# One diagonal product per head in the scan of a two-layer hybrid block, with log step sizes in the exponents

## The chip, the cores and the metric

One core of a Trainium2 chip runs the whole program. The metric is the device time of one execution in microseconds (us); a time of the kernel is the median of several executions. Engines are named as the profile names them: PE (TensorE, matmuls; PEld its weight loads), DVE (VectorE), ACT (ScalarE), POOL (GpSimd), SP (SyncE, which issues the DMAs).

## The reference

Two layers of a block over 1024 latent tokens and 256 context tokens of width 1024. Each layer has a mixer with three head groups (window attention, global attention, a bidirectional state-space scan), an output projection and a gated feed-forward part, in float32. The change is in the scan. For each direction, with steps `dt`, decays `a` and chunks of 128 tokens, the reference computes

```python
xd = xs * dt
acum = cumsum(dt * a)                     # within a chunk
seg = acum[l] - acum[s]
lmat = exp(where(causal, seg, -inf))
y_diag = einsum((C_l . B_s) * lmat, xd)   # inside the chunk
y_off = einsum(C_l, h_start) * exp(acum)  # from the state before the chunk
```

for 8 heads of 64, with 2 groups of B and C of state size 128. The backward direction does the same on the reversed sequence with its own `dt` and `a`, and both results are added; then comes a skip term `xs * d_skip` and a product with `silu(z)`.

## The kernel before, in words

The program is a row of stages with a barrier between them: modulation and input projection, norm and rotation, attention, `project_ssd` (projection of the scan's inputs, convolution, step sizes), `scan`, `project_out`, feed-forward. Within a stage each engine has its own instruction queue, written by hand, and semaphores order them; an engine runs its queue strictly in order.

`project_ssd` multiplies 12 blocks of weights on PE (three passes in fp32r each). Beside it DVE works out the step sizes (L1606 to L1624), then the sums of the modulation (`ada.sums`, which wait for ScalarE's `ada.silu`), then the convolution (L1650, L1655); ScalarE takes the projections out of PSUM (L1547), smooths them (L1590) and PE transposes the result (L1521).

`scan` works on chunks of 128 tokens: ten in layer 0 (two of context first), and in layer 1 ten for the states but eight with outputs. First the backward states are made (PE L1795, POOL L1743, DVE L2080 and L2084), with the exponents of the first chunks prepared meanwhile. Then comes the forward loop, one turn per chunk `o`, with these queues:

- PE: `states(o)` (L1853), `offsets(o)` (L1870), `products(o+1)` (L1839), `diagonal(o)` (L1886, L1887), `segments(o+2)` (L1824, L1826).
- ScalarE: `exponents(o+1)` (L1941), `build_steps(o+2)` (L1926, L1929), `squares(o-1)` (L1953).
- VectorE: `state(o)` (L2000, then L2004, which ends the state), `offsets(o)` (L2015, L2017), `gated(o+1)` (L1988), `close(o)` (L2026, L2029, L2032).
- GpSimd: `end_factor(o+1)` (L1751, waits for the state addition L2004), `add_skip(o)` (L1777, waits for L2017), `factors(o+1)` (L1763, L1765, L1768).

The exponents of a chunk are made by matmuls: `sides` holds the running sums of `dt * a` of both directions, each split in a rounded part and a rest; they are transposed into `turned_sides`, from which ScalarE makes `steps` and `picks` (64 rows in use), and `segments` multiplies those into PSUM on top of a mask. ScalarE's exponentials of the two directions go to `e_f` and `e_b`, two sets of each; DVE multiplies both by the products C.B; and `diagonal` multiplies, per head, `e_f` by `xd_f` and `e_b` by `xd_b` into one PSUM tile. `xd_f` and `xd_b` are the inputs times the step sizes, made by GpSimd.

Of the kernel before, what the change touches and what calls it, by code (L numbers as in the profile page):

```python
# [25 lines left out]
ALU = mybir.AluOpType  # L26
# [5 lines left out]
P = 128  # L32
# [82 lines left out]
class Plan:  # L115


    def __init__(self, nc, ctx, arrays):
# [32 lines left out]
            for j, x in enumerate(("dt", "dta", "eac", "cdec", "wde")))  # L151
        self.mixab = at("mix_ab", [P, 4, TT, P], F32, kb=90)
# [1247 lines left out]
def project_ssd(pl, l, last):  # L1400
# [30 lines left out]
    step, acted = pl.sem(f"{tag}_step"), pl.sem(f"{tag}_acted")  # L1431
# [24 lines left out]
    with nc.Block() as block:  # L1456
# [70 lines left out]
        def _(act):  # L1527
# [69 lines left out]
        def _(dve):  # L1597
            done = [0]

            def chain(ins):  # L1600
# [20 lines left out]
                                           in1=dend[:, :, :], op0=ALU.max, op1=ALU.add))  # L1621
            chain(dve.scalar_tensor_tensor(out=dta[:, :, :], in0=dt[:, :, :], scalar=-1.0,
# [38 lines left out]
def scan(pl, l, last):  # L1661
# [9 lines left out]
    ROWS = 8 * CH  # L1671
    steps = [at(f"{tag}_steps{i}", [P, CH, P], F32R, kb=26 + 4 * i) for i in range(2)]
    picks = [at(f"{tag}_picks{i}", [P, 2, P], F32R, kb=68 + i) for i in range(2)]
    sides = at(f"{tag}_sides", [P, TT, 2, 4, CH], F32R, kb=52)
# [9 lines left out]
    e_f, e_b = both("ef", [CH, P], 34, 170), both("eb", [CH, P], 38, 174)  # L1684
    xd_f, xd_b, xfe = both("xdf", [512], 42, 178), both("xdb", [512], 44, 180), both("xfe", [512], 46, 182)
# [23 lines left out]
    names = ("xfe_in", "xd_in", "skip_in", "steps_in", "seg_full", "exp_f", "exp_b", "g_full", "e_done",  # L1709
# [13 lines left out]
    with nc.Block() as block:  # L1723
# [10 lines left out]
        def _(pool):  # L1734
# [19 lines left out]
            def factors(o):  # L1754


                c, y, s = chunk(o), output(o), o % 2
                x = heads(xb[:, c, 0:512])
                if y is None:
                    return  # L1760
                if y >= 2:
                    pool.wait_ge(q["diag_full"], y - 1)
                pool.tensor_tensor(heads(xd_f[s][:, :]), x, per_head(dt, c, FW), ALU.mult) \  # L1763
                    .then_inc(q["xd_in"], 1)
                pool.tensor_tensor(heads(xd_b[s][:, :]), x, per_head(dt, c, BW), ALU.mult) \  # L1765
                    .then_inc(q["xd_in"], 1)
# [12 lines left out]
            factors(0)  # L1779
            for o in range(TT):  # L1780
                if o + 1 < TT:
                    end_factor(o + 1)
                add_skip(o)
                if o + 1 < TT:
                    factors(o + 1)

        @block.tensor
        def _(pe):
# [10 lines left out]
            def turn(r):  # L1799

                if r == 0:
                    pe.wait_ge(q["sides_in"], 4)
                else:
                    pe.wait_ge(q["kept"], r)
                for i, c in enumerate(rounds[r]):
                    tr = pe.transpose(pl.bank(5)[0:ROWS, P * i:P * (i + 1)],
                                      raw(sides[:, c, :, :, :]).rearrange("p a b h -> p (a b h)"), pl.c(IDENT))
                tr.then_inc(q["turned"], 1)

            def segments(o):  # L1810
# [4 lines left out]
                pe.wait_ge(q["steps_in"], y + 1)  # L1815
                if y == 0:
                    pe.wait_ge(q["shut_in"], 3)
                    pe.wait_ge(q["padded"], 4)
# [55 lines left out]
            def diagonal(o):  # L1874
                y, s = output(o), o % 2
                if y is None:
                    return
                pe.wait_ge(q["e_done"], y + 1)
                pe.wait_ge(q["xd_in"], y * 2 + 2)
# [18 lines left out]
            segments(1)  # L1898
            for o in range(TT):
                states(o)  # L1900
                offsets(o)
                products(o + 1)
                diagonal(o)
                segments(o + 2)

        @block.scalar
        def _(act):
# [6 lines left out]
            def build_steps(o):  # L1914
# [4 lines left out]
                if y == 0:  # L1919
                    act.wait_ge(q["folded"], 10)  # L1920
# [7 lines left out]
                for h in range(CH):  # L1928
# [4 lines left out]
            def exponents(o):  # L1933
# [3 lines left out]
                if y >= 2:  # L1937
                    act.wait_ge(q["diag_full"], y - 1)
                for d, (e, done) in enumerate(((e_f, "exp_f"), (e_b, "exp_b"))):
                    act.wait_ge(q["seg_full"], y * 2 + d + 1)  # L1940
                    act.activation(e[o % 2][:, :, :].rearrange("p h l -> p (h l)"),  # L1941
# [15 lines left out]
            for d in range(2):  # L1957
                for i in range(2):
                    act.activation(sides[:, :, i, 2 * d, :], plain(d), ACT.Copy).then_inc(q["sides_hi"], 1)
            keep(0)  # L1960
# [16 lines left out]
        def _(dve):  # L1977
            def gated(o):
                y, s = output(o), o % 2
# [3 lines left out]
                for e, done in ((e_f[s], "exp_f"), (e_b[s], "exp_b")):  # L1983
                    dve.wait_ge(q[done], y + 1)
                    for k in range(GROUPS):
                        half = e[:, 4 * k:4 * k + 4, :]
                        product = pl.bank(4)[:, P * k:P * (k + 1)].unsqueeze(1).broadcast_to([P, 4, P])
                        ins = dve.tensor_tensor(half, half, product, ALU.mult)  # L1988
# [45 lines left out]
            def constants():  # L2034
# [8 lines left out]
                chain(dve.tensor_tensor(fold[:, :], pl.c(IDENT, 32), pl.c(IDENT + 32, 32), ALU.add))  # L2043
                chain(dve.tensor_tensor(fold[:, 0:16], fold[:, 0:16], fold[:, 16:32], ALU.add))
# [6 lines left out]
                chain(dve.tensor_tensor(sign[:, 1:2], upto(47), upto(63), ALU.subtract))  # L2051

            def split_sides():
                for d in range(2):
                    for i in range(2):
                        dve.wait_ge(q["sides_hi"], 2 * d + i + 1)
                        dve.tensor_tensor(sides[:, :, i, 2 * d + 1, :], pl.dtr[:, :, CH * d:CH * (d + 1)],
# [2098 lines left out]
```

## Time and profile before

| | |
|---|---|
| median of 3 runs | 3281.9 us (3279.8 to 3283.09) |
| profiled execution, its own time | 3276.59 us |
| its span, first to last instruction | 3274.8 us |
| mean granted clock of TensorE | 0.982 |
| busy share: PE, DVE, ACT, POOL | 94%, 66%, 36%, 45% |
| scan of layer 0, of layer 1 | about 628 to 740 us, 2330 to 2427 us |

Times in rows are microseconds from the start of the span unless marked ns. A row of the timeline has the start, the time, the engine, the line of the kernel, the operation, and what it writes and reads; behind it in brackets the idle time of the engine just before it and what ended that. Instructions that overlap a little are merged, with their number.

### The profile page before, as it was taken

How to read it: one execution, taken by the hardware profiler on the slowest of the kernel's cores; microseconds unless marked ns; L12 is line 12 of the kernel's file. 1: busy time of each engine (PE TensorE's matmuls, PEld its weight loads, DVE VectorE, ACT ScalarE, POOL GpSimd, SP SyncE). 2: the span in 40 equal slices, each digit the busy share in tenths (PEclk: the TensorE clock that was granted, in tenths of full speed). 3: DMA queues.
4: the chain of work that ended last, by engine and by line, in shares of the span. 5: the costliest groups of instructions: out<-in, count | busy, mean ns of one | idle time of the engine just before them, and what ended most of it. 6: DMA issues, size and time to landing. Idle time of an engine off the chain costs nothing. (4 is left out here: it accounts for less than half of the span.)

```text
span 3274.8 us, 43633 instructions
## 1 busy us (share of the span) xinstructions
PE 3091.9 (94%) x16570; PEld 2625.1 (80%) x16570; DVE 2163.4 (66%) x3294; ACT 1181.9 (36%) x2273; POOL 1483.1 (45%) x1151
## 2 busy tenths in 40 slices
PE   4999989899999999999998999999899999999997
PEld 3798878688778888888886789878787778887886
DVE  8757977685676666645667467947776575555556
ACT  5267742361432222221113347742443323222113
POOL 0544222354434445445555464213454455555665
PEclk9999999999999999999999999999999999999999
DMA  8200042003222433425331200031022222224331
GB/s 330 97 8 1 1 141 71 15 27 129 65 83 71 140 127 126 140 81 206 125 112 49 90 8 1 1 123 33 17 94 78 80 88 78 84 90 155 99 94 65
DMA packets 96175, 280.13 MB, mean 86 GB/s; under 512 B 8416, under 2 KB 21856, under 8 KB 94560
## 3 DMA queue, kind: packets, MB, share of 16 engines
q1 hardware_dynamic: 91264, 257.42, 23.0%
q10 hardware_dynamic: 4704, 19.92, 1.5%
q8 instruction: 132, 2.16, 0.3%
q14 instruction: 75, 0.61, 0.1%
HBM read 224.89 MB, written 52.43 MB: 85 GB/s over the span
## 5 line engine op out<-in xcount | busy, mean ns | idle before, releaser
L3990 DVE SCALAR_TENSOR_TENSOR x_res<-ps,mod,x_res 128x512 f32<-128x512 f32 (+1 forms) x448 | 308.1, 689 | 234.8 <-PE ps L215 233.9
L3395 POOL TENSOR_TENSOR h_a_lo<-f_wraw,h_a_hi 128x512 fp32r<-128x512 f32 x126 | 183.7, 1474 | 390.8 <-ACT h_a_hi L3390 390.8
L213 PE MATMUL ps<-f_ahi,f_whi 128*128 128x512 f32 (+1 forms) x896 | 341.5, 381 | 11.6 <-DVE x_res L3990 8.8
L214 PE MATMUL ps<-f_alo,f_whi 128*128 128x512 f32 (+1 forms) x896 | 328.3, 366 | 0.0
L215 PE MATMUL ps<-f_ahi,f_wlo 128*128 128x512 f32 (+1 forms) x896 | 328.1, 366 | 0.0
L214 PE MATMUL ps<-h_lo,h_a_hi 128*128 128x512 f32 (+1 forms) x720 | 250.1, 347 | 0.0
L213 PEld LDWEIGHTS ps<-f_ahi,f_whi 128*128 128x128 f32 x896 | 169.8, 190 | 51.9 <-DVE x_res L3990 12.5
L213 PE MATMUL ps<-h_hi,whic 128*128 128x512 f32 (+1 forms) x544 | 199.0, 366 | 7.8 <-DVE wloc L466 7.8
L3746 POOL TENSOR_TENSOR f_alo<-f_gated,f_ahi 128x512 fp32r<-128x512 f32 (+1 forms) x95 | 120.2, 1282 | 180.7 <-ACT f_ahi L3936 179.6
L214 PE MATMUL ps<-h_lo,whic 128*128 128x512 f32 (+1 forms) x544 | 196.8, 362 | 0.0
L215 PE MATMUL ps<-h_hi,wloc 128*128 128x512 f32 (+1 forms) x544 | 196.6, 361 | 0.0
L213 PE MATMUL ps<-h_hi,h_a_hi 128*128 128x512 f32 (+1 forms) x576 | 193.8, 337 | 0.6 <-ACT f_gated L3499 0.6
L3936 ACT ACTIVATE f_ahi<-f_gated 128x512 fp32r<-128x512 f32 (+1 forms) x95 | 51.7, 582 | 393.9 <-PE ps L215 376.2
L214 PEld LDWEIGHTS ps<-f_alo,f_whi 128*128 128x128 f32 x896 | 170.0, 190 | 29.7 <-issue 3.4
L215 PE MATMUL ps<-h_hi,h_a_lo 128*128 128x512 f32 (+1 forms) x576 | 193.7, 336 | 0.0
L215 PEld LDWEIGHTS ps<-f_ahi,f_wlo 128*128 128x128 f32 x896 | 169.9, 190 | 27.4
L3518 DVE TENSOR_TENSOR h_u<-h_u,ps 128x512 f32<-128x512 f32 x144 | 95.6, 685 | 141.3 <-PE ps L215 141.2
L1275 DVE TENSOR_REDUCE at_st<-ps 128x1 f32<-128x640 f32 (+2 forms) x144 | 155.0, 1076 | 51.1 <-PE ps L1202 50.6
L3493 ACT ACTIVATE f_gated<-h_a 128x512 f32<-128x512 f32 x36 | 22.8, 632 | 415.6 <-DVE h_a L3518 415.6
L3395 POOL TENSOR_TENSOR h_s_lo<-h_s_sum,h_s_hi 128x512 fp32r<-128x512 f32 x108 | 167.2, 1561 | 10.2 <-ACT h_s_hi L3390 10.2
L213 PE MATMUL ps<-h_t_hi,h_s_hi 128*128 128x512 f32 x432 | 168.3, 390 | 2.5 <-DVE h_u L3518 2.5
L214 PE MATMUL ps<-h_t_lo,h_s_hi 128*128 128x512 f32 x432 | 168.2, 389 | 0.0
(397 smaller groups left out, 8976.7 us busy)
## 6 DMA issues: line engine op xcount, KB each, us to landing
f_wraw<-in_w_ffn SPq DMA_DIRECT2D x130, 512.0 KB, 4.5
ada_w<-in_w_ada SPq DMA_DIRECT2D x56, 512.0 KB, 5.9
h_hi_f<-in_w_ada SPq DMA_DIRECT2D x56, 512.0 KB, 4.1
o_wraw<-in_w_out SPq DMA_DIRECT2D x28, 512.0 KB, 3.6
act_spill<-f_gated SPq DMA_DIRECT2D x20, 640.0 KB, 3.4
f_gated<-act_spill SPq DMA_DIRECT2D x19, 640.0 KB, 5.2
wrawc<-in_w_in SPq DMA_DIRECT2D x22, 512.0 KB, 3.6
x_spill<-x_res ACTq DMA_DIRECT2D x16, 640.0 KB, 5.5
```

The source lines that it names most:

```text
L213: pe.matmul(out, w_hi, h_hi, start=first, stop=False)
L214: pe.matmul(out, w_hi, h_lo, start=False, stop=False)
L215: return pe.matmul(out, w_lo, h_hi, start=False, stop=last)
L1275: dve.tensor_reduce(mx[w.h], w.scores(), AX.X, ALU.max).then_inc(maxed, 1)
L3395: pool.tensor_tensor(self.flat(self.lo[f]), src, raw(self.flat(self.hi[f])), ALU.subtract) \
L3493: act.activation(gated[:, 0:512], self.a[:, :], ACT.Silu).then_inc(self.silued, 1)
L3518: dve.tensor_tensor(out, left[:, :], self.bank(p, bank), ALU.add).then_inc(self.combined, 1)
L3746: pool.tensor_tensor(act_lo[:, f, t0:t0 + tn], act_source(i, f, c), raw(act_hi[:, f, t0:t0 + tn]), ALU.subtract).then_inc(act_in[c], 1)
L3936: act.activation(act_hi[:, f, t0:t0 + tn], act_source(i, f, c), ACT.Copy) \
L3990: dve.scalar_tensor_tensor(out=x, in0=pl.bank(down_bank(i) + d % 2, tn), scalar=pl.mod[:, G2 + n, who:who + 1], in1=x, op0=ALU.mult, op1=A ...
```

## The change

The diagonal product of a chunk becomes one matmul per head. The step sizes move from the right-hand side into the exponents, `dt * exp(s) = exp(s + log dt)`: a logarithm of `dt` is made in `project_ssd`, split like the running sums, and adds a third pair of rows per direction to `sides` (96 rows instead of 64). The two exponentials then share the right-hand side `xb` and can be added before the gating. GpSimd does that addition (`sum_exponents`) and takes over half of the steps' rows (`late_steps`), and no longer makes `xd_f` and `xd_b`. There are three sets of exponentials instead of two, and segments, exponents and steps run one chunk further ahead. Core of the diff:

```diff
@@ project_ssd, ScalarE and VectorE
                 take(at, 0)
                 if at.n == 0:
+                    act.wait_ge(log_in, 1)
+                    act.activation(pl.log_dt[:, :, :], pl.log_dt[:, :, :], ACT.Ln)
                     ada.silu(act)
...
+            dve.tensor_scalar(pl.log_dt[:, :, :], dt[:, :, :], 1.0e-37, None, ALU.max).then_inc(log_in, 1)
@@ scan, GpSimd
                 if y >= 2:
-                    pool.wait_ge(q["diag_full"], y - 1)
-                pool.tensor_tensor(heads(xd_f[s][:, :]), x, per_head(dt, c, FW), ALU.mult)
-                pool.tensor_tensor(heads(xd_b[s][:, :]), x, per_head(dt, c, BW), ALU.mult)
+                    pool.wait_ge(q["y4"], y - 1)
...
+            def late_steps(o):
+                y = output(o)
+                if y is None or y < 2:
+                    return
+                pool.wait_ge(q["seg_full"], 2 * y - 2)
+                pool.wait_ge(q["steps_in"], 2)
+                values = turned_sides[0:4 * CH, P * y:P * (y + 1)].unsqueeze(1).broadcast_to([4 * CH, 4, P])
+                of_head = low[0:4 * CH, 4:CH].unsqueeze(2).broadcast_to([4 * CH, 4, P])
+                pool.tensor_tensor(steps[y % 2][0:4 * CH, 4:CH, :], values, of_head, ALU.mult) \
+                    .then_inc(q["late_steps_in"], 1)
+            def sum_exponents(o):
+                y, s = output(o), o % 3
+                if y is None:
+                    return
+                pool.wait_ge(q["exp_f"], y + 1)
+                pool.wait_ge(q["exp_b"], y + 1)
+                both_ways, backwards = (e[s][:, :, :].rearrange("p h l -> p (h l)") for e in (e_f, e_b))
+                pool.tensor_tensor(both_ways, both_ways, backwards, ALU.add).then_inc(q["e_sum"], 1)
...
             factors(0)
+            late_steps(2)
+            sum_exponents(0)
+            sum_exponents(1)
             for o in range(TT):
                 if o + 1 < TT:
                     end_factor(o + 1)
+                late_steps(o + 3)
+                if o + 2 < TT:
+                    sum_exponents(o + 2)
                 add_skip(o)
                 if o + 1 < TT:
                     factors(o + 1)
@@ scan, TensorE
-                    pe.matmul(out, e_f[s][:, h, :], xd_f[s][:, HD * h:HD * (h + 1)], start=True, stop=False)
-                    mm = pe.matmul(out, e_b[s][:, h, :], xd_b[s][:, HD * h:HD * (h + 1)], start=False,
-                                   stop=True)
+                    mm = pe.matmul(out, e_f[s][:, h, :], xb[:, c, HD * h:HD * (h + 1)], start=True, stop=True)
...
             segments(1)
+            segments(2)
             for o in range(TT):
...
-                segments(o + 2)
+                segments(o + 3)
@@ scan, ScalarE
-                for h in range(CH):
+                for h in range(CH if y < 2 else CH // 2):
                     ins = act.activation(steps[y % 2][0:ROWS, h, :], src, ACT.Identity, ...)
...
+                act.activation(sides[:, :, 2, 2 * d, :], pl.log_dt[:, :, CH * d:CH * (d + 1)], ACT.Copy)
...
             exponents(skipped)
+            build_steps(skipped + 2)
+            exponents(skipped + 1)
             for o in range(TT):
-                if o + 1 > skipped:
-                    exponents(o + 1)
                 if o + 2 > skipped + 1:
-                    build_steps(o + 2)
+                    exponents(o + 2)
+                if o + 3 > skipped + 2:
+                    build_steps(o + 3)
@@ scan, VectorE
-                for e, done in ((e_f[s], "exp_f"), (e_b[s], "exp_b")):
-                    dve.wait_ge(q[done], y + 1)
-                    for k in range(GROUPS):
-                        half = e[:, 4 * k:4 * k + 4, :]
+                dve.wait_ge(q["e_sum"], y + 1)
+                for k in range(GROUPS):
+                    half = e_f[s][:, 4 * k:4 * k + 4, :]
```

Besides these, VectorE gets two more splits of `sides` and three more small operations on the constants of `steps` and `picks` ahead of the scan.

## Rows read from the trace of the kernel before

**Rows 1.** Two stretches: length, busy time of each engine, TensorE's granted clock, DMA.

```profile
core 0: us, PE busy (x) PEld busy (x) DVE busy (x) ACT busy (x) POOL busy (x), PEclk, DMA share, GB/s
642.00:655.00 13.00, 10.13 (x47) 7.83 (x45) 10.28 (x15) 10.29 (x20) 9.88 (x8) 1.00 0.00 0
655.00:729.00 74.00, 73.96 (x484) 66.71 (x485) 64.53 (x93) 51.38 (x125) 43.18 (x41) 1.00 0.11 30
```

**Rows 2.** Timeline of VectorE in the forward loops of both layers.

```profile
665.51 0.69 DVE L2004 TENSOR_TENSOR s_hf<-s_hf,ps 128x512 f32<-128x512 f32 x1
...
679.77 1.57 DVE L2029 TENSOR_TENSOR s_t<-s_t,s_t 128x512 f32<-128x512 f32 x1
...
725.54 0.69 DVE L2004 TENSOR_TENSOR s_hf<-s_hf,ps 128x512 f32<-128x512 f32 x1
...
2369.28 0.69 DVE L2004 TENSOR_TENSOR s_hf<-s_hf,ps 128x512 f32<-128x512 f32 x1
...
2412.12 0.69 DVE L2004 TENSOR_TENSOR s_hf<-s_hf,ps 128x512 f32<-128x512 f32 x1
```

**Rows 3.** Timeline of GpSimd over one turn in layer 0.

```profile
676.50 1.28 POOL L1777 TENSOR_TENSOR s_t<-s_t,s_skip 128x512 f32<-128x512 f32 x1 [0.75 <-DVE s_t L2017]
677.74 1.05 POOL L1763 TENSOR_TENSOR s_xdf<-xb_tok,step_dt 128x512 f32<-128x512 f32 x1
...
679.74 1.05 POOL L1768 TENSOR_TENSOR s_skip<-xb_tok,prm 128x512 f32<-128x512 f32 x1
683.47 1.04 POOL L1751 TENSOR_TENSOR s_xfe<-xb_tok,step_wde 128x512 f32<-128x512 f32 x1 [2.68 <-DVE s_hf L2004]
```

**Rows 4.** One line of VectorE: durations in ns (least, median, most).

```profile
L2026 DVE TENSOR_TENSOR s_t<-s_t,ps x18: 686/686/690, 662.2 to 2422.5; 128x512 f32<-128x512 f32 x18
```

**Rows 5.** Timeline of TensorE: a diagonal begins, segments begin, next states.

```profile
666.80 0.33 PE L1886 MATMUL ps<-s_xdf,s_ef 128*128 128x64 f32 x2
...
670.29 0.48 PE L1824 MATMUL ps<-s_shut,s_ident 128*128 128x512 f32 x1
...
672.22 0.38 PE L1853 MATMUL ps<-s_xfe,xb_tok 128*128 128x256 f32 x1
```

**Rows 6.** Groups by form on GpSimd: number, busy us, mean ns, idle before.

```profile
L3738 POOL TENSOR_TENSOR f_wlo<-f_wraw,f_whi 128x1024 fp32r<-128x1024 f32 x36 | 86.4, 2399 | 2.8
...
L1161 POOL TENSOR_TENSOR at_q_two<-at_qst,small 64x256 fp32r<-64x256 f32 x68 | 41.4, 609 | 254.5 <-PE ps L1202 253.9
```

**Rows 7.** Timeline of VectorE and GpSimd before the loop of layer 0.

```profile
643.20 0.69 DVE L2084 TENSOR_TENSOR s_hb<-s_hb,ps 128x512 f32<-128x512 f32 x1 [2.19 <-PE ps L1795]
...
651.10 1.49 POOL L1763 TENSOR_TENSOR s_xdf<-xb_tok,step_dt 128x512 f32<-128x512 f32 x1
...
656.08 0.69 DVE L1997 COPY s_hf<-ps 128x512 f32<-128x512 f32 x1 [1.29 <-PE ps L1853]
```

**Rows 8.** Timeline of VectorE, the first three states in layer 1.

```profile
2350.93 0.69 DVE L1997 COPY s_hf<-ps 128x512 f32<-128x512 f32 x1
...
2354.54 0.69 DVE L2004 TENSOR_TENSOR s_hf<-s_hf,ps 128x512 f32<-128x512 f32 x1 [2.19 <-PE ps L1853]
...
2359.94 0.69 DVE L2004 TENSOR_TENSOR s_hf<-s_hf,ps 128x512 f32<-128x512 f32 x1
```

**Rows 9.** Timeline of VectorE, the last product of layer 0's scan.

```profile
737.37 0.69 DVE L2032 TENSOR_TENSOR mix_c<-s_t,s_z 128x512 f32<-128x512 f32 x1
```

**Rows 10.** Timeline of ScalarE in layer 0's projection: load of the logarithm's table.

```profile
440.26 1.28 ACT L1536 ACT_TABLE_LOAD   x1
```

**Rows 11.** Timeline of VectorE in the projections of layer 0 and layer 1.

```profile
451.13 1.23 DVE L303 SCALAR_TENSOR_TENSOR ada_product<-ada_w,ada_cond 128x1024 f32<-128x1024 f32 x1 [6.45 <-ACT ada_cond L291]
...
493.71 1.23 DVE L303 SCALAR_TENSOR_TENSOR ada_product<-ada_w,ada_cond 128x1024 f32<-128x1024 f32 x1 [0.69 <-DMA ada_w<-in_w_ada]
...
508.25 1.32 DVE L1650 TENSOR_SCALAR c_u<-c_pad,prm 128x256 f32<-128x256 f32 x3
...
2198.12 0.33 DVE L1630 TENSOR_TENSOR step_wde<-step_dt,c_step 128x160 f32<-128x160 f32 x1 [13.52 <-ACT step_cdec L1559]
```

**Rows 12.** Timeline of TensorE in layer 0's projection.

```profile
517.82 1.10 PE L1521 MATMUL ps<-const,c_u 128*128 128x128 f32 x4 [2.04 <-ACT c_u L1590]
```

More of the change, by code:

```diff
@@ L1430, in project_ssd @@
     av = pl.at(f"{tag}_av", [P, 2 * CH], F32, kb=84)
-    step, acted = pl.sem(f"{tag}_step"), pl.sem(f"{tag}_acted")
+    step, acted, log_in = pl.sem(f"{tag}_step"), pl.sem(f"{tag}_acted"), pl.sem(f"{tag}_log_in")
     sums = (((AFTER, dend, FW), (BEFORE, dend, BW), (UPTO, eac, FW)),
@@ L1683, in scan @@
                                           for s, kb in enumerate((kb0, kb1))]
-    e_f, e_b = both("ef", [CH, P], 34, 170), both("eb", [CH, P], 38, 174)
-    xd_f, xd_b, xfe = both("xdf", [512], 42, 178), both("xdb", [512], 44, 180), both("xfe", [512], 46, 182)
+    e_f, e_b = ([at(f"{tag}_{name}{i}", [P, CH, P], F32, kb=kb) for i, kb in enumerate(kbs)]
+                for name, kbs in (("ef", (34, 170, 42)), ("eb", (38, 174, 178))))
+    xfe = both("xfe", [512], 46, 182)
     hf = [at(f"{tag}_hf{s}", [P, 512], F32, kb=48 + 2 * s) for s in range(2)]
@@ L1815, in segments @@
                 pe.wait_ge(q["steps_in"], y + 1)
+                if y >= 2:
+                    pe.wait_ge(q["late_steps_in"], y - 1)
                 if y == 0:
@@ L1874, in diagonal @@
             def diagonal(o):
-                y, s = output(o), o % 2
+                c, y, s = chunk(o), output(o), o % 3
                 if y is None:
@@ L1959, in _ @@
                     act.activation(sides[:, :, i, 2 * d, :], plain(d), ACT.Copy).then_inc(q["sides_hi"], 1)
+                act.activation(sides[:, :, 2, 2 * d, :], pl.log_dt[:, :, CH * d:CH * (d + 1)], ACT.Copy) \
+                    .then_inc(q["sides_hi"], 1)
             keep(0)
@@ L1978, in gated @@
             def gated(o):
-                y, s = output(o), o % 2
+                y, s = output(o), o % 3
                 if y is None:
@@ L1982, in gated @@
                 dve.wait_ge(q["g_full"], y + 1)
-                for e, done in ((e_f[s], "exp_f"), (e_b[s], "exp_b")):
-                    dve.wait_ge(q[done], y + 1)
-                    for k in range(GROUPS):
-                        half = e[:, 4 * k:4 * k + 4, :]
-                        product = pl.bank(4)[:, P * k:P * (k + 1)].unsqueeze(1).broadcast_to([P, 4, P])
-                        ins = dve.tensor_tensor(half, half, product, ALU.mult)
+                dve.wait_ge(q["e_sum"], y + 1)
+                for k in range(GROUPS):
+                    half = e_f[s][:, 4 * k:4 * k + 4, :]
+                    product = pl.bank(4)[:, P * k:P * (k + 1)].unsqueeze(1).broadcast_to([P, 4, P])
+                    ins = dve.tensor_tensor(half, half, product, ALU.mult)
                 ins.then_inc(q["e_done"], 1)
@@ L2043, in constants @@
                 chain(dve.tensor_tensor(fold[:, :], pl.c(IDENT, 32), pl.c(IDENT + 32, 32), ALU.add))
+                chain(dve.tensor_tensor(fold[:, :], fold[:, :], pl.c(IDENT + 64, 32), ALU.add))
                 chain(dve.tensor_tensor(fold[:, 0:16], fold[:, 0:16], fold[:, 16:32], ALU.add))
@@ L2051, in constants @@
                 chain(dve.tensor_tensor(sign[:, 1:2], upto(47), upto(63), ALU.subtract))
+                for d, (k0, k1) in enumerate(((79, 63), (95, 79))):
+                    chain(dve.scalar_tensor_tensor(out=sign[:, d:d + 1], in0=sign[:, d:d + 1], scalar=upto(k0),
+                                                   in1=upto(k1), op0=ALU.add, op1=ALU.subtract))
             def split_sides():
                 for d in range(2):
-                    for i in range(2):
-                        dve.wait_ge(q["sides_hi"], 2 * d + i + 1)
-                        dve.tensor_tensor(sides[:, :, i, 2 * d + 1, :], pl.dtr[:, :, CH * d:CH * (d + 1)],
+                    for i in range(3):
+                        dve.wait_ge(q["sides_hi"], 3 * d + i + 1)
+                        whole = pl.log_dt if i == 2 else pl.dtr
+                        dve.tensor_tensor(sides[:, :, i, 2 * d + 1, :], whole[:, :, CH * d:CH * (d + 1)],
                                           raw(sides[:, :, i, 2 * d, :]), ALU.subtract).then_inc(q["sides_in"], 1)
```

22 lines of the change are left out of this document (9 added, 13 removed).

## The prediction

> **What bounds the kernel now.** I read the busy shares of the page first (TensorE busy 94% of a span of 3274.8 us) and then only the stretches that the change touches: the two scan stages (628 to 740 and 2330 to 2427 us) and the projection stages ahead of them. The view by stretches shows that in the forward part of the scan (655 to 729 us) TensorE has no free time, 73.96 of 74.00 us, with the clock granted in full, while GpSimd works 43.18 us of it [rows 1]. So the forward loop runs at TensorE's pace. The timeline of VectorE gives that pace: the addition that ends a chunk's state (L2004) starts at 665.51 and at 725.54, seven turns apart, 60.03 us or 8.58 a turn; in layer 1 five turns take 42.84 us [rows 2]. These twelve turns, 102.87 us, are the stretch in which a new pace would count.
>
> The timelines of VectorE and GpSimd side by side show a second thing, on which the forecast rests. GpSimd's last factor (L1768) runs from 679.74 to 680.79 [rows 3]. VectorE's L2029, an addition of two SBUF tiles that takes 0.69 us when left alone, starts at 679.77 and ends at 681.34 [rows 2], which is 0.55 us after GpSimd's instruction ends. It stood still until GpSimd was through. L2026, which takes one operand from PSUM, lasts 686 to 690 ns in all 18 cases although GpSimd is at work beside it [rows 4]. So an operation of VectorE with both operands in SBUF and an instruction of GpSimd exclude each other, and one with a PSUM operand is free. In a turn three operations of VectorE are of the first kind (L2029, L2032, L2000), and they now fall almost wholly into GpSimd's pause.
>
> **The change, part by part.** *TensorE, diagonal.* 32 matmul instructions of a chunk become 16. The 32 take from 666.80 to 670.29, 3.49 us [rows 5], so 1.75 go, and a turn of TensorE alone would be 8.58 - 1.75 = 6.8 us. That gain counts only if nothing else needs longer than 6.8.
>
> *VectorE and ScalarE.* Two of four gating products go (0.69 us each when alone, like L2026 [rows 4]), four of eight step activations go. Both engines had room and get more; no gain by itself.
>
> *GpSimd.* Two factors go, of 1.00 us from start to start (L1763 to L1768 is 2.00 for two [rows 3]). There come `sum_exponents`, 1024 elements a partition with two full operands, and `late_steps`, 512 elements on 32 partitions with one operand repeated. The trace has neither. For the sum the nearest row is L3738, two full operands of 1024 elements, 2.40 us in the mean [rows 6]; below it cannot be shorter than the 512-element addition L1777, 1.24 to the next start [rows 3], above I take twice the 1.49 of a hindered 512 [rows 7], 3.0. I take 2.40, or 2.36 from start to start. For the late steps a bound below would be a price that falls with the partitions; L1161 has half the partitions and half the elements of L1763 and takes 0.61 [rows 6], so the elements count and not the partitions. Bounds 0.3 and 1.24, taken 1.00 as L1763.
>
> A rule of the Trainium skill gives the sum another price. The row shows 2.40 us for 1024 elements with two operands, and 1.27 for 512 (L1777). The page GPSIMD Engine Reference, section Instruction dispatch, puts the floor of a two-input body at about 2.5 cycles per element at 1.2 GHz. By it the sum would be an estimated 2.13 us and the whole forecast some 3 us lower, 3287; by the row it stays at 3290. The row is nearer to what will run, so I keep it.
>
> *The new order on GpSimd's queue* is what decides. In a turn it now runs: end factor (`end_factor`, L1751, which waits for the state addition L2004 just ended), late steps, sum, `add_skip` (L1777), skip factor (L1768). `add_skip` used to come second; now the late steps and the sum for a chunk two ahead stand in front of it, and L2029 of the present chunk waits for it. L2029 will be released when GpSimd has already begun the skip factor, so it stands still for that too. Behind it on VectorE stand L2032, L2000 and L2004, and the end of L2004 is what the next end factor waits for. That is a closed loop: 1.00 + 1.00 + 2.36 + 1.24 + 1.05 = 6.65 for GpSimd, 0.55 for L2029 after the release, and 2.13 from the end of L2029 (681.34 [rows 2]) to the start of the next L1751 (683.47 [rows 3]). Together 9.3 us, against 6.8 for TensorE. TensorE's work of the turn (products, diagonal, segments, states, offsets) fits within it, since the exponentials of the chunk after next are finished a turn earlier.
>
> So the loop gets slower by 0.7 us a turn. Of the twelve turns the last of each layer has no late steps: 12 x 9.3 - 2 x 1.0 = 109.6, against 102.87: **+6.7 us**.
>
> *Start of the loop, layer 0.* GpSimd's L1763 at 651.10 takes 1.49; in its place stands the skip factor, to 652.55, then late steps (1.00) and the sum (2.40), to 655.95. The gating pair takes some 1.3 (two operations like L2026, a little overlapped), to 657.3; the state copy L1997 started 1.29 after the last gating product [rows 7], so it starts at 658.55 and ends at 659.2, and 9.3 later the state of the second chunk stands at 668.5. Before it stood at 666.20 (665.51 + 0.69 [rows 2]): **+2.3**. The three extra small operations and two extra splits of VectorE (0.2 each, 1.0 in all) are covered here by VectorE's wait of 2.19 us at 643.20 [rows 7]; uncovered they would cost 1.0.
>
> *Start, layer 1.* Segments of the first chunk now stand before the first states on TensorE, 8 matmuls, 1.93 us (670.29 to 672.22 [rows 5]), of which 1.4 show, since the first states (L1853) could not be used before VectorE had ended its backward chain: L1997 starts at 2352.35 instead of 2350.93 [rows 8]. The second state stood 4.3 us after that copy began (2350.93 to 2354.54 + 0.69 [rows 8]), so now at 2356.65. GpSimd ends the first sum, does the end factor and late steps to 2359.04; segments of the third chunk wait for that, 1.9, then the states, 0.9, and L2004 ends at about 2362.8, where it ended at 2360.63 [rows 8]: **+2.2**. VectorE's 1.0 has no such cover in layer 1; some 0.3 of it should show: **+0.3**.
>
> *End of each scan.* From the last state (726.23) to the last product L2032 (738.06 [rows 9]) it was 11.8 us, with two diagonals of 3.5 and the queue of TensorE full. Now TensorE has 1.75 a diagonal and VectorE sets the end: from the last state 2.6 to the end of the chunk's `add_skip`, 1.1 for the skip factor, 0.55 and 0.65 for L2029 and L2032, 1.3 for the two offset products, 0.1 and 1.27 for the last `add_skip`, 1.45 for the last two operations: 9.1. **-2.7 in each layer, -5.4.** Layer 1 ends alike.
>
> *The projection ahead.* A logarithm is put into ScalarE's queue between two uses of another table. A table load takes 1.28 us [rows 10]; two of them and the logarithm between make 2.9, an estimate with 0.35 for the logarithm. They delay the activation on which VectorE's modulation sums wait; those start at 451.13, released by ScalarE, and the convolution starts at 508.25 with no idle time before it, and TensorE waits 2.04 us at 517.82 for the result [rows 11, 12]. That is a chain without cover in layer 0. One wait for a transfer, 0.69 at 493.71 [rows 11], may swallow part. Bounds 0 and 2.9; I take **+2.4**. In layer 1 VectorE stands idle 13.5 us after its sums [rows 11], which hides it.
>
> *Nothing:* 96 instead of 64 rows in steps and picks (an instruction has the same elements per partition), the third set of exponentials (space only).
>
> **The sum.** 6.7 + 2.3 + 2.2 + 0.3 - 5.4 + 2.4 = +8.5 us. On the profiled execution's 3276.6 that is 3285.1; the runs' median is 3281.9, 5.3 above it, and the forecast goes from the median: **3290**.
>
> **Rivals.** *TensorE goes on setting the loop* (the other side). If GpSimd's chain were shorter than 6.8, that is if its five instructions took 4.1 instead of 6.65, twelve turns would be 82.0, a gain of 20.9, and the total about -19: 3263. For it speaks that TensorE sets the loop now; against it that no GpSimd row comes near such prices. *The sum is cheap* (near 1.24): a turn of 8.2, total about -6: 3276; it decides from a chain under 8.6. *The projection's stall is swallowed*: +6.1, 3288, within what counts as no change. *Dearer waits*: a sum of 3.0 or late steps hindered: turns of 9.7 to 9.9, 3295 to 3299. *The clock falls:* TensorE would idle some 2.5 us a turn; if its clock went to the lower level, 6.8 would become up to 13 and the total some +50. With idle time in it (10.13 busy of 13.00) the stretch 642 to 655 kept a granted clock of 1.00 [rows 1], so I give it little. The Trainium skill, page TensorE: Matmul & The Clock Gate, section HAM oscillation, warns of loops whose pauses put the clock down each time; the row does not show it here.
>
> **How the numbers follow.** Forecast as worked out 0.56 (own range 3286 to 3294); stall swallowed 0.15; dearer waits 0.14; clock 0.02; TensorE sets the loop 0.07; cheap sum 0.06. Range 3282 to 3299 leaves out the TensorE rival, most of the cheap sum and the clock. A change under 0.2% (6.6 us, about what a measurement of this kernel can tell from none) gets the swallowed stall mostly, the cheap sum and the lower edge of the forecast: 0.25; faster 0.07; slower 0.68.
>
> **What would show it.** In the profile after: L2004 starts about 9.3 us apart; GpSimd's five instructions without pause from one L1751 to the end of the skip factor, then a pause of some 2.6; L2029 ending 0.55 after the skip factor; TensorE idle about 2.5 a turn; the wait at 517.82 about 2.4 longer. Wrong I would be if the sum takes far from 2.4, or if L2029 gets in before the skip factor and that shortens the turn, or if VectorE's sums in the projection make up the delay.

## The result, and the profile after

The changed kernel takes 3298.0 us (median of 5, 3293.7 to 3302.2) and the kernel before, run beside it, 3279.8 (5 runs): a ratio of 1.0056, 95% interval 1.0045 to 1.0066. It is slower by 18.2 us, as the sign of the forecast has it and at the upper edge of its range, but by twice the 8.5 worked out. The profiled execution took 3302.2 us (span 3300.4), at the upper end of its runs.

The loop first. Timeline of GpSimd over one turn in layer 0 (answers to [rows 3]), then of VectorE over the same turn (answers to [rows 2]):

```profile
691.97 1.04 POOL L1756 TENSOR_TENSOR s_xfe<-xb_tok,step_wde 128x512 f32<-128x512 f32 x1 [2.68 <-DVE s_hf L2036]
692.97 1.03 POOL L1780 TENSOR_TENSOR s_steps<-s_turned_sides,s_low 32x512 fp32r<-32x512 f32 x1
693.97 2.38 POOL L1791 TENSOR_TENSOR s_ef<-s_ef,s_eb 128x1024 f32<-128x1024 f32 x1
696.31 1.26 POOL L1800 TENSOR_TENSOR s_t<-s_t,s_skip 128x512 f32<-128x512 f32 x1
697.54 1.03 POOL L1769 TENSOR_TENSOR s_skip<-xb_tok,prm 128x512 f32<-128x512 f32 x1
701.25 1.04 POOL L1756 TENSOR_TENSOR s_xfe<-xb_tok,step_wde 128x512 f32<-128x512 f32 x1 [2.68 <-DVE s_hf L2036]
```

```profile
672.64 0.69 DVE L2036 TENSOR_TENSOR s_hf<-s_hf,ps 128x512 f32<-128x512 f32 x1
...
697.67 1.45 DVE L2061 TENSOR_TENSOR s_t<-s_t,s_t 128x512 f32<-128x512 f32 x1 [1.69 <-POOL s_t L1800]
699.16 0.69 DVE L2064 TENSOR_TENSOR mix_c<-s_t,s_z 128x512 f32<-128x512 f32 x1
699.77 0.68 DVE L2032 TENSOR_TENSOR s_hf<-s_hf,step_cdec 128x512 f32<-128x512 f32 x1
700.49 0.69 DVE L2036 TENSOR_TENSOR s_hf<-s_hf,ps 128x512 f32<-128x512 f32 x1
...
736.62 0.69 DVE L2036 TENSOR_TENSOR s_hf<-s_hf,ps 128x512 f32<-128x512 f32 x1
```

The five instructions stand without a gap, the end factor comes back after 9.28 us, and GpSimd's pause of 2.68 is the time that VectorE needs from L2061 to the end of L2036. L2061 is released at 697.67, when the skip factor (L1769) has begun, and ends at 699.12, 0.55 after it. TensorE's stretch shows the rest (length, busy time of the engines, granted clock):

```profile
core 0: us, PE busy (x) PEld busy (x) DVE busy (x) ACT busy (x) POOL busy (x), PEclk, DMA share, GB/s
666.15:738.30 72.15, 60.89 (x310) 52.56 (x310) 52.49 (x73) 34.39 (x82) 49.79 (x37) 0.88 0.11 30
```

It is busy 60.89 of 72.15 us at a granted clock of 0.88, where it had no free time at 1.00 [rows 1]. The mean hides that most turns ran at full clock. Here are the first two turns from one state addition to the next:

```profile
672.64:681.93 9.29, 6.94 (x40) 5.93 (x40) 6.60 (x9) 5.45 (x15) 6.61 (x5) 1.00 0.10 28
681.93:691.20 9.27, 8.52 (x34) 7.57 (x35) 6.61 (x9) 2.49 (x5) 6.58 (x5) 0.63 0.11 28
```

The third, fourth and sixth turns have 1.00 again and the fifth has 0.63, and all six take 9.27 to 9.31 us. At full clock TensorE needs 6.94 us of a turn, and in the slow turn 8.52, with some of its matmuls left to the next (8.30 there, at 1.00); all are under 9.3. In the projection the wait that was 2.04 us [rows 12] is 4.49, behind two more table loads (timelines of ScalarE and TensorE):

```profile
451.50 1.28 ACT L1584 ACT_TABLE_LOAD   x1
452.80 0.34 ACT L1584 ACTIVATE log_dt<-log_dt 128x160 f32<-128x160 f32 x1
453.14 1.28 ACT L292 ACT_TABLE_LOAD   x1
...
522.51 2.09 PE L1522 MATMUL ps<-const,c_u 128*128 128x128 f32 x10 [4.49 <-ACT c_u L1593]
```

What I had not seen is in the start of layer 1's loop, where a copy (L2029) makes the first state and two additions (L2036) end the second and the third. Timeline of VectorE (answers to [rows 8]), and of TensorE between these two additions:

```profile
2370.50 0.69 DVE L2029 COPY s_hf<-ps 128x512 f32<-128x512 f32 x1 [1.11 <-PE ps L1884]
...
2374.11 0.69 DVE L2036 TENSOR_TENSOR s_hf<-s_hf,ps 128x512 f32<-128x512 f32 x1 [2.19 <-PE ps L1884]
...
2376.86 3.19 DVE L2032 TENSOR_TENSOR s_hf<-s_hf,step_cdec 128x512 f32<-128x512 f32 x1
2382.79 0.69 DVE L2036 TENSOR_TENSOR s_hf<-s_hf,ps 128x512 f32<-128x512 f32 x1 [2.74 <-PE ps L1884]
...
2437.51 0.69 DVE L2036 TENSOR_TENSOR s_hf<-s_hf,ps 128x512 f32<-128x512 f32 x1
...
2446.84 0.69 DVE L2064 TENSOR_TENSOR mix_c<-s_t,s_z 128x512 f32<-128x512 f32 x1
```

```profile
2374.85 0.71 PE L1870 MATMUL ps<-c_feat,b_feat 128*128 128x128 f32 x4 [0.85 <-DVE s_hf L2036]
2377.22 0.77 PE L1855 MATMUL ps<-s_shut,s_ident 128*128 128x512 f32 x1 [1.66 <-issue]
2377.79 0.63 PE L1857 MATMUL ps<-s_steps,s_picks 128*128 128x512 f32 x1
...
2380.77 1.91 PE L1884 MATMUL ps<-s_xfe,xb_tok 128*128 128x256 f32 x4
2382.47 1.43 PE L1901 MATMUL ps<-s_hf,c_feat 128*128 128x256 f32 x4
```

The second addition comes 8.68 us after the first, where it was 5.40 [rows 8]. TensorE stands until 2377.22; the row names no releaser, but GpSimd's late steps, for which these segments wait, end at 2377.12. It then runs the segments (L1855, L1857) and the states (L1884) for the third state in 5.25 us (2377.22 to 2382.47), with rows of 0.63 and 1.91 us instead of about 0.40 and 1.03: at the lower of its clock's two levels, granted 0.50 here:

```profile
2371.00:2377.00 6.00, 3.15 (x14) 1.94 (x12) 2.91 (x6) 3.77 (x8) 5.73 (x4) 0.95 0.00 0
2377.00:2383.00 6.00, 5.78 (x14) 4.59 (x15) 3.26 (x2) 3.01 (x5) 3.94 (x3) 0.50 0.00 0
```

### The profile page after: what moved, and what is told of

Same layout as the page of the kernel before. It is cut to its first block and busy times, and to the rows that moved or that the text cites. A ratio compares the mean times of both kernels' runs of the same rounds, so it can differ in the third digit from the quotient of the medians.

```text
span 3300.4 us, 43013 instructions
## 1 busy us (share of the span) xinstructions
PE 3088.0 (94%) x16282; PEld 2617.3 (79%) x16282; DVE 2149.3 (65%) x3270; ACT 1168.3 (35%) x2227; POOL 1504.8 (46%) x1147
```

## The experiments

All were timed in 5 rounds beside the kernel before; the changed kernel's 3298.0 stands for comparison (the median of the kernel before was 3279.9 to 3280.9 beside these runs). A turn is the time from the start of one state addition to the next.

**1. The sum on VectorE** (run sum_vector), GpSimd's longest link taken out of its chain.

```
-pool.tensor_tensor(both_ways, both_ways, backwards, ALU.add)
...
             for o in range(TT):
                 state(o)
+                if o + 2 < TT:
+                    sum_exponents(o + 2)        # now dve.tensor_tensor
```

> The changed kernel with one part moved: the addition of the two directions' exponentials goes from GpSimd to VectorE, right behind the state addition. Theory (the turn of the loop is a closed chain through GpSimd's queue, and the sum is its longest link): GpSimd's chain loses 2.36 us, VectorE gets about 1.35 (two SBUF operands, 1024 elements, twice the 0.69 of 512). VectorE's own work is then some 7.5 us a turn, TensorE's 6.8; I expect turns of 7.6 to 8.2 us instead of 9.3, some 1.1 to 1.7 less in each of twelve turns, and a median of 3277 to 3285 where the changed kernel has 3298. Rival A (TensorE's lower clock, not GpSimd, makes the turn): turns stay over 9, median within 4 us of 3298. Rival B (VectorE's added work costs as much as it frees): turns about 8.8 to 9.3.

3282.5 us, ratio 1.0006 (0.9997 to 1.0015); turns of 8.01. The time and the turn are as the theory has them; rivals A and B fall. Timeline of VectorE and GpSimd in a turn of this run:

```profile
689.07 1.22 DVE L2091 TENSOR_TENSOR s_ef<-s_ef,s_eb 128x1024 f32<-128x1024 f32 x1
...
689.12 2.08 POOL L1756 TENSOR_TENSOR s_xfe<-xb_tok,step_wde 128x512 f32<-128x512 f32 x1 [2.68 <-DVE s_hf L2022]
...
693.53 1.45 DVE L2047 TENSOR_TENSOR s_t<-s_t,s_t 128x512 f32<-128x512 f32 x1 [0.25 <-POOL s_t L1790]
```

VectorE needs 1.22 for what GpSimd did in 2.37, but here it began 0.05 ahead of GpSimd's end factor, which took 2.08 instead of 1.04. The exclusion works both ways. The Trainium skill, page SBUF — State Buffer, section SBUF: two separate sides, calls the shared ports an exclusive lock, kept for a whole instruction, between GpSimd operations that read SBUF and VectorE operations with two SBUF inputs; this pair of rows agrees.

**2. The logarithm early** (run log_early).

```
 act.activation(log1[:, :, :], size[:, :, :], ACT.Ln).then_inc(acted, 1)
+act.wait_ge(log_in, 1)
+act.activation(pl.log_dt[:, :, :], pl.log_dt[:, :, :], ACT.Ln)
```

> The changed kernel with the logarithm of the step sizes put directly behind ScalarE's earlier logarithm, so that both use one table load. Theory (two table loads on the path to TensorE's first wait in the projection of layer 0): the wait at the transposes falls from 4.49 back to about 2.0 to 2.3 us and the time by 2.0 to 2.6 us, to about 3295.5; layer 1 the same as in the changed kernel. Rival (the stall is swallowed later, so it costs nothing): wait shorter, but the time within 1 us of the changed kernel's. What separates them in a single profile is the start of the attention stage of layer 0 against the start of its projection.

3293.4 us, ratio 1.0042 (1.0028 to 1.0056). The wait of TensorE is back at 1.95 us. From the projection's start (the first exponential of the step sizes) to VectorE's first operation on the constants of the scan it is 191.5 us (440.04 to 631.52), against 193.6 in the changed kernel (442.60 to 636.15) and 191.3 before (439.81 to 631.12): 2.1 of the stall reach the end of the projection. The median fell by 4.6; the part above 2.1 is within the spread of the runs.

**3. The skip factor later** (run skip_after).

```
+                if 1 <= o < TT - 1:
+                    pool.wait_ge(q["h_scaled"], o)
                 pool.tensor_tensor(heads(xskip[s][:, :]), x, skip_w, ALU.mult)
```

> The changed kernel with one wait added on GpSimd: the skip factor starts only when VectorE has scaled its state (the last of three operations that take both operands from SBUF). Nothing is taken from any engine. Theory (VectorE's addition is locked out by the skip factor for about 0.8 us a turn, and the port that both engines share is the bound: 6.65 us of GpSimd and 2.07 of VectorE in a turn): turns of 8.7 instead of 9.3, about -0.6 in each of twelve turns, median about 3291. Rival (no lock, the 1.45 us of that addition is its own price or TensorE's clock sets the turn): a later skip factor only lengthens GpSimd's chain, turns of 9.3 to 10, median 3298 or above.

3288.6 us, ratio 1.0026 (1.0014 to 1.0037); seven turns of layer 0 from 671.94 to 733.04, 8.73 each in the mean, against 9.14. That is 0.41 less a turn and not 0.6; single turns were 8.54 to 9.28 and the last 7.84. In the profiles the two scans, from the first split to the last product, are 3.6 and 2.9 us shorter (111.10 to 107.49, 100.07 to 97.20). So an added wait makes the scans 6.5 us faster, and the rival, by which it could only lengthen them, falls: the lock-out of L2061 was a link of the chain. The median fell by 9.4; the part above 6.5 isn't explained by the edit.

**4. GpSimd's order turned** (run skip_ahead): the skip addition and the skip factor ahead of the sum.

```
-                if o + 2 < TT:
-                    sum_exponents(o + 2)
                 add_skip(o)
                 if o + 1 < TT:
                     factors(o + 1)
+                if o + 2 < TT:
+                    sum_exponents(o + 2)
```

> The changed kernel with the order of GpSimd's queue changed: the addition of the skip term and the next skip factor stand ahead of the sum of the exponentials instead of behind it. Nothing is added or taken. Theory (VectorE's addition of two SBUF tiles waits as long as GpSimd has the next instruction ready, so it now waits for the skip factor and the sum, 1.03 + 2.36, and the chain stays the same): turns of 9.0 to 9.5, median 3295 to 3300. Rival (VectorE gets the shared port at the next border between two instructions of GpSimd, as in the run sum_vector, where its sum went ahead of GpSimd's factor): the addition gets in between the skip factor and the sum, the sum then runs beside VectorE's other work, turns of 8.2 to 8.8, median 3285 to 3292.

3298.7 us, ratio 1.0055 (1.0042 to 1.0068), turns of 9.27 to 9.37. The number is the theory's, the way to it is not:

```profile
695.06 1.05 POOL L1769 TENSOR_TENSOR s_skip<-xb_tok,prm 128x512 f32<-128x512 f32 x1
695.50 1.16 DVE L2061 TENSOR_TENSOR s_t<-s_t,s_t 128x512 f32<-128x512 f32 x1
696.07 2.80 POOL L1791 TENSOR_TENSOR s_ef<-s_ef,s_eb 128x1024 f32<-128x1024 f32 x1
696.69 2.73 DVE L2064 TENSOR_TENSOR mix_c<-s_t,s_z 128x512 f32<-128x512 f32 x1
```

L2061 got in between the skip factor and the sum (1.16, and the sum waited to 2.80), as the rival had it. But the next VectorE operation of that kind, L2064, then stood until the sum was through (2.73 for 0.69). So the turn stayed where it was: in the changed kernel VectorE waits for `add_skip` behind the sum, here it waits for the sum itself. In these runs three things helped: fewer instructions of both kinds (runs 1 and 5), a start that doesn't lock the other engine out (run 3), and an operand left in PSUM (run 9).

**5. The late steps back on ScalarE** (run steps_scalar): `late_steps` and its wait taken out, `for h in range(CH)` for every chunk.

> The changed kernel with one part undone: all eight step activations of a chunk are ScalarE's again and GpSimd's late steps are gone. Theory (the turn is GpSimd's chain): one link of 1.00 us less, turns of 8.3 instead of 9.3 (the last turn of each layer, which has no late steps in the changed kernel either, stays at 8.3), so ten turns less 1.0, and about 1 less at the start of each layer: median 3298 - 10 to 12 = 3286 to 3288. ScalarE has some 5.1 us of work in a turn of 9.3 and gets 1.6 more, so it does not become the bound. Rival (the steps now come later on ScalarE, behind the exponentials, and TensorE's segments wait for them): turns of 8.8 to 9.3, median 3293 to 3298.

3282.5 us, ratio 1.0006 (0.9997 to 1.0015), turns of 8.31. More than forecast, because the start of layer 1 changes too: segments follow the products without a pause there and at full clock, and the second addition comes 5.32 us after the first, not 8.68. Timeline of TensorE at that place in this run:

```profile
2363.12 0.71 PE L1854 MATMUL ps<-c_feat,b_feat 128*128 128x128 f32 x4 [0.85 <-DVE s_hf L2020]
2363.82 0.47 PE L1839 MATMUL ps<-s_shut,s_ident 128*128 128x512 f32 x1
2364.12 0.40 PE L1841 MATMUL ps<-s_steps,s_picks 128*128 128x512 f32 x1
...
2365.78 1.02 PE L1868 MATMUL ps<-s_xfe,xb_tok 128*128 128x256 f32 x4
2366.64 1.03 PE L1885 MATMUL ps<-s_hf,c_feat 128*128 128x256 f32 x4
```

Segments and states take 2.82 us (2363.82 to 2366.64) for 5.25. The granted clock from 2363.00 to 2369.00 is 1.00. So of the 3.3 lost there 2.4 are the clock, and the pause for GpSimd's late steps is what went ahead of its fall: without the late steps there was no pause and no fall.

**6. Each diagonal matmul twice** (run diag_twice): `for h in [h for h in range(CH) for _ in range(2)]`.

> The changed kernel with each of the 16 diagonal matmul instructions of a chunk issued twice, with the same operands and destination, so that TensorE gets its 1.75 us a turn back. Theory (TensorE's saving is off the path; it idles about 2.4 us a turn): the turn stays at 9.3, the loop at most 1 us longer in all, and the end of each scan about 1.75 longer: +2 to +5 in all if the clock plays no part. Rival (what was not forecast comes from TensorE's clock, which falls because it idles): the granted clock in the loop is back near 1.00 instead of 0.90, the stage behind the scan starts at a higher clock, and the median is the same as or up to 4 us below the changed kernel's 3298 in spite of the added work.

3297.4 us, ratio 1.0054 (1.0040 to 1.0068). Turns stay at 9.28, so TensorE's saving is worth nothing in the loop, and the end of each scan is longer (11.83 us from the last addition to the last product, as before the change, for 9.68 and 9.33). The clock in the loop is 1.00 again, and yet a turn is as long: the 0.88 does not make the loop slow. The median, though, is the rival's and not the theory's +2 to +5: the two scans are 4.6 us longer in the profile (113.17 and 102.57 for 111.10 and 100.07), and the time is the same. The output projection right behind the scan gives most of it back. From the last product to TensorE's first multiplication by a weight (o_whi) it takes 11.80 and 11.14 us, against 13.08 and 13.13 in the changed kernel: 3.3 less, at a granted clock of 0.71 and 0.85 for 0.66 and 0.61.

**7. Work for TensorE behind the scan** (runs tail and tail_short): 30 and 18 small matmuls behind the last diagonal.

```
+            for _ in range(18):
+                pe.matmul(pl.bank(0)[:, 0:P], pl.c(IDENT), pl.c(IDENT), start=True, stop=True)
```

> The changed kernel with 30 small matmuls (identity by identity, 128 columns, into a bank that nobody reads any more; about 4.6 us) behind the last diagonal of each scan, where TensorE would idle 5.6 us before the output projection. Theory (part of the loss lies behind the scan: the output projection starts at the lower clock since TensorE had been idle): the granted clock in the 8 us after the scan's last product is 0.8 or more instead of 0.53 to 0.66, the projection behind it ends 1.5 to 2 us earlier in each layer, median 3294 to 3296 where the changed kernel has 3298. Rival (the clock there follows from the loop's pauses before, or the added matmuls delay the projection by as much): clock as before, median 3297 to 3301.

> The run tail with 18 matmuls instead of 30 behind each scan's last diagonal: there each took two passes, 6.92 us in all and not the 4.6 planned, and the projection began 2.1 us later than in the changed kernel, which ate what the clock gave (its first block took 2.81 us instead of 4.16). 18 take 4.15 us and end ahead of the scan's last product. Theory: granted clock 0.9 or more in the 8 us behind the last product, the projection's start not delayed, 1.5 to 2.5 us a layer gained: median 3294 to 3296. Rival (the clock drops in the idle time that is left): clock under 0.8, median 3297 to 3300.

3302.0 us, ratio 1.0064 (1.0051 to 1.0078), and 3297.3 us, ratio 1.0054 (1.0041 to 1.0067). Granted clock in 8 us from the last product of layer 1, one row each of the kernel before, the changed kernel and tail_short:

```profile
2423.95:2431.95 8.00, 3.77 (x20) 3.59 (x21) 4.01 (x7) 5.54 (x11) 2.71 (x5) 0.79 0.51 190
```

```profile
2446.84:2454.84 8.00, 3.87 (x17) 3.53 (x18) 3.73 (x7) 5.65 (x11) 2.32 (x4) 0.58 0.55 192
```

```profile
2443.77:2451.77 8.00, 3.98 (x34) 3.60 (x34) 4.16 (x7) 5.38 (x11) 2.52 (x5) 1.00 0.54 186
```

The granted clock is what the theory asked for, the times are the rival's. The 30 matmuls also delay the projection (its first matmuls begin 4.70 and 5.84 us after the last product, for 2.63). The 18 don't delay it, but they keep the clock up only for the projection's first group of matmuls. The second group of layer 1 (L2402, L2439 and L2441 are the same line) is slow again; rows of the kernel before, the changed kernel, diag_twice and tail_short:

```profile
2431.46 3.81 PE L2402 MATMUL ps<-o_diag,mix_c 128*128 128x128 f32 x32 [1.61 <-DVE h_lo L2499]
```

```profile
2454.62 5.59 PE L2439 MATMUL ps<-o_diag,mix_c 128*128 128x128 f32 x32 [1.50 <-DVE h_lo L2536]
```

```profile
2452.73 3.81 PE L2439 MATMUL ps<-o_diag,mix_c 128*128 128x128 f32 x32 [1.50 <-DVE h_lo L2536]
```

```profile
2451.18 5.44 PE L2441 MATMUL ps<-o_diag,mix_c 128*128 128x128 f32 x32 [2.84 <-DVE h_lo L2538]
```

So tail_short wins only 0.2 and 0.5 us up to the first multiplication by a weight (12.91 and 12.61 for 13.08 and 13.13), and its median moved by 0.7, within the spread. The gain of 1.5 to 2.5 us a layer did not come.

**8. The kernel before, only later** (run before_late): nine small dependent operations ahead of the constants.

```
             split_sides()
+            lag(9)
             constants()
```

> The kernel before the change with nothing of the change in it but its lateness: nine small dependent operations of VectorE (0.2 us each, 1.9 in all) are put between the splits and the constants at the start of both scans, as much later as VectorE is there in the changed kernel. Theory (in layer 1 the backward chain falls out of step with GpSimd's factors, so that its scalings wait for GpSimd again and again): VectorE's backward chain in layer 1 takes 15 to 17 us from its first copy to its last addition instead of 13.4, the loop starts 3.5 to 5.5 later, in layer 0 nothing changes (TensorE's turn covers it), median 3283 to 3285 where the kernel before has 3280. Rival (the lateness costs itself and nothing more): 1.9 later in layer 1, chain still 13.4 long, median 3281.5 to 3282.

3284.2 us, ratio 1.0014 (1.0004 to 1.0023). In layer 1 the copy of the first state comes 4.0 later, counted from the first split, 2.9 by the lateness itself and 1.1 by a longer backward chain (first copy to the start of the last addition: 12.72 before, 13.83 here, 14.06 in the changed kernel). So falling out of step costs 1.1 to 1.3, not the 1.6 to 3.6 expected, and the lateness shows in full. The rival (no cost beside the lateness) falls too. In layer 0, where I expected nothing, the backward chain ended 1.9 later: 2.9 is more than its wait of 2.19 covers [rows 7].

**9. A version that beats both** (runs best, best_start, best_both): the edits of 1 to 3 together, and from the third chunk on the backward exponentials left in PSUM so that the sum has one SBUF operand; then the third chunk's steps all on ScalarE; then the 18 matmuls.

```
+                    if d == 1 and y >= 2:
+                        to = pl.ps[:, 1024:2048]
...
-                        pe.wait_ge(q[exp], y)
+                        pe.wait_ge(q["e_sum" if d == 1 and y >= 3 else exp], y)
```

> A version meant to beat both kernels: the sum on VectorE as in the run sum_vector, the logarithm early as in log_early, the skip factor behind the state's scaling as in skip_after, and from the third chunk on the backward direction's exponentials are left in PSUM, where the segments were, so that the sum has only one operand in SBUF and does not lock GpSimd out (in sum_vector the end factor stood 1.05 us for it). Theory: VectorE's own chain sets the turn, 0.69 + 1.22 + 1.36 + 1.27 + 0.68 + 0.69 + 0.61 + 0.72 = 7.25 us; I expect turns of 7.3 to 7.6 instead of 8.0, some 5 to 8 us less than sum_vector over twelve turns and 2.2 less for the logarithm: median 3272 to 3276. Rival (the added wait of the segments for the sum holds TensorE, or the clock falls): turns of 8 or more, median 3279 to 3283.

> The run best with the third chunk's eight step activations all on ScalarE; GpSimd makes late steps from the fourth chunk on. Theory (the second state of layer 1 waits for GpSimd's late steps of the third chunk and for the segments behind them, 8.4 us from the first state addition to the second in best and 8.7 in the changed kernel, 5.3 in steps_scalar): 5.5 to 6.5 there, 1 to 2 less at the start of layer 0 too, turns 7.02 as in best, median 3258 to 3261 where best has 3263. Rival (the longer build on ScalarE delays the second chunk's exponentials by 1.64 and gives it back): 7.5 to 9 there, median 3262 to 3265.

> The run best_start with the 18 matmuls of tail_short behind each scan. Theory: what each does adds up, 3 to 5 us under best_start: median 3254 to 3258. Rival (in best the loop has TensorE nearly always busy and the clock full, so that there is less to win behind it): at most 1.5 us under best_start.

3263.1 us, ratio 0.9947 (0.9934 to 0.9961); 3257.1, ratio 0.9929 (0.9916 to 0.9942); 3254.6, ratio 0.9920 (0.9907 to 0.9933). The first two fell further than expected (to 3272 and 3258 at the least). The third is 2.5 under the second, between the 3 to 5 of the theory and the 1.5 of its rival, and their runs overlap. Timeline of VectorE and GpSimd in a turn of the run best:

```profile
695.40 1.04 POOL L1770 TENSOR_TENSOR s_skip<-xb_tok,prm 128x512 f32<-128x512 f32 x1 [2.54 <-DVE s_hf L2021]
696.01 1.22 DVE L2096 TENSOR_TENSOR s_ef<-s_ef,ps 128x1024 f32<-128x1024 f32 x1
696.40 1.04 POOL L1755 TENSOR_TENSOR s_xfe<-xb_tok,step_wde 128x512 f32<-128x512 f32 x1
...
700.25 0.69 DVE L2050 TENSOR_TENSOR s_t<-s_t,s_t 128x512 f32<-128x512 f32 x1
```

Sum and end factor run side by side, 1.22 and 1.04; L2050 waits for nobody. A turn is 7.02, and VectorE is busy 48.16 of the 49.17 us of the seven turns of layer 0. With the old diagonal TensorE alone needed 8.58 a turn [rows 2], so its saving is worth something here, as in the turns of 8.01 and 8.31 of runs 1 and 5. In best_start the second addition of layer 1 follows 5.59 after the first (8.37 in best).

## Why the prediction was right in sign and too small

The forecast terms beside what the profile measured:

- *Loop*, +6.7: seven turns of layer 0 take 63.98 for 60.03, five of layer 1 45.42 (2392.09 to 2437.51) for 42.84: **+6.5**. The chain, the turn of 9.3, the 0.55 and the sum's price (2.37) all came as worked out, and runs 1, 3 and 5 move the turn by the links that they touch. TensorE's free time is 2.35 us in a turn at full clock that no slow one precedes (9.29 less 6.94; 2.5 forecast) and 0.75 in a slow one.
- *Start, layer 0*, +2.3: from the first split (635.20, before 630.49) to the first addition 37.44 us for 35.02: **+2.4**. VectorE's lateness of 1.9 was covered there.
- *Projection*, +2.4: the wait grew by 2.45; run 2 gives **2.1** of it back at the projection's end.
- *End of the scans*, -5.4: 11.83 became 9.68 and 9.33: **-4.65**.
- *Start, layer 1*, +2.2 and +0.3: from the first split (2346.77, before 2331.56) to the second addition 36.02 us for 28.38: **+7.6**. This is the step that failed most. "VectorE's 1.0 has no such cover in layer 1; some 0.3 of it should show": it came 1.9 later, since two of its small operations (L2082 and L2083, 0.76 and 0.97 for about 0.2) were hindered as well, where before it was one (L2051, 0.91), and all of it shows; the backward chain grew by another 1.3 (run 8). The first states behind the segments cost 1.2 (1.4 forecast). And of the next state I wrote "segments of the third chunk wait for that, 1.9, then the states, 0.9": GpSimd's late steps ended where I put them (6.6 after the copy started, 6.7 forecast), but segments and states took 5.25, not 2.8, at the lower clock.

The scans and the projection so make about +14.0, and 8.5 was forecast. A second step failed that the sum doesn't name: without a reason it puts the output projection behind each scan at nothing. From the scan's last product to the first multiplication by a weight that stage took 11.45 and 11.08 us before and 13.08 and 13.13 after the change: **+3.7**. The time lies in its second group of matmuls, which ran at full clock before and at a granted 0.60 and 0.65 after (layer 1 in run 7; layer 0 here, the kernel before and the changed one):

```profile
746.14 2.92 PE L2402 MATMUL ps<-o_diag,mix_c 128*128 128x128 f32 x24 [1.81 <-DVE h_lo L2499]
```

```profile
755.08 4.54 PE L2439 MATMUL ps<-o_diag,mix_c 128*128 128x128 f32 x24 [2.00 <-DVE h_lo L2536]
```

With TensorE's work given back (run 6) 3.3 of the 3.7 go away. But before_late, whose loop is the old one, has 13.09 and 13.28 there, so what puts the clock down is not shown. With the 3.7 the terms make 17.7 of the 18.2. That they meet so closely is luck in part: the two profiles differ by 25.6 us, and the other 8 lie in stages without any edit, such as the attention and the feed-forward between the scans, where what caused them stays open.

The range held the time by luck too. The forecast's own range, 3286 to 3294, missed it; 3298.0 lies where the rival of dearer waits was put (3295 to 3299), and its condition did not come: no sum took 3.0 (2.34 to 2.39) and no turn 9.7.

The rival of a falling clock had a chance of 0.02 and a price of 50 us for the whole loop. The clock did fall in some turns of the loop, but there TensorE's 8.5 us still fit in the 9.3 of the chain through GpSimd, which hid it (run 6). Where nothing hid it, it cost 2.4 in one start of a loop and 3.7 in the two output projections. So the rival's mechanism was part of the miss, at other places and for 6.1 us in place of 50. The Trainium skill, page TensorE: Matmul & The Clock Gate, section HAM oscillation, warns of a loop whose waits between bursts of matmuls put the clock down each time. The fall behind the pause in layer 1's start agrees with that (granted 0.50); in the loop the clock fell only in some turns, with a mean of 0.88. The rivals of a cheap sum and of TensorE as the bound fall by the same rows as the loop, and that of a swallowed stall by run 2.

## What to carry to other kernels

When work moves to an idle engine, follow its queue as a closed chain through all engines before counting what the busy engine saves: here TensorE lost 1.75 us of work a turn and the turn grew by 0.7, since the new instructions stood ahead of an addition that VectorE waited for. Where VectorE and GpSimd share a turn, count both engines' SBUF work as one budget, and leave an operand in PSUM where it already is; that edit and the three of runs 1 to 3 together turned a loss of 0.6% into a gain of 0.5%. And price TensorE's work behind a new pause at both clock levels, in the stage behind the loop too.

## What the hardware showed

Which of the two engines goes first when both wait was not the same in two rows: in skip_ahead L2061, waiting since 695.50, went ahead of GpSimd's sum, while L2032 of the changed kernel, waiting since 2376.86 behind the late steps, saw the sum go first and took 3.19 us. A GpSimd product on 32 partitions (L1780, 1.03) costs as much as one of the same 512 elements a partition on 128 (L1756, 1.04).
